# Moving the last step of the mLSTM head norms from GpSimd to VectorE

## The edit

The squares of a head become one ScalarE instruction for all four token blocks, without the sum (`head_squares`); the sum becomes a reduction on VectorE (`head_sums`). ScalarE still makes the root's first value (`head_roots`), now one head later. The Newton step and the scaling by the root move from GpSimd to VectorE (`normed_head`); the step is done by `newton`, which has three small instructions in a chain. GpSimd keeps the gate (`gated_head`) and the gains, each gain now inside the loop over heads, and the gate comes after two heads instead of three. In the loop VectorE does `head_sums` and `normed_head` ahead of `heads_out(h, 0)`; those of the last heads stand between the `mixed_low` operations behind the loop, normed heads 4 to 7 behind `heads_out(7, 1)`.

```diff
--- before.py
+++ after.py
@@ -513,7 +513,8 @@
         bc_in = [sem(f"bc_in{i}") for i in range(BC_RING)]
         l_qk, l_w, l_a, l_wm, l_o, l_h = sem("l_qk"), sem("l_w"), sem("l_a"), sem("l_wm"), sem("l_o"), sem("l_h")
         l_kq = sem("l_kq")
-        n_rs, n_h, n_tr = sem("n_rs"), sem("n_h"), sem("n_tr")
+        n_sq, n_sum, n_rs, n_h, n_tr, n_g = (
+            sem("n_sq"), sem("n_sum"), sem("n_rs"), sem("n_h"), sem("n_tr"), sem("n_g"))
         o_tr, o_cp, o_out = sem("o_tr"), sem("o_cp"), sem("o_out")
 
         block = ctx.enter_context(nc.Block())
@@ -821,36 +822,12 @@
 
             pool.wait_ge(gain_in, 16)
             pool.wait_ge(o_sig, 4)
-            heads_steps = [POOL_STEPS]
-
-            def pool_chain(ins):
-
-                heads_steps[0] += 1
-                ins.then_inc(gstep, 1)
-                pool.wait_ge(gstep, heads_steps[0])
-
-            def gains(h):
-
+            def gated_head(h):
                 hv = slice(h * P, (h + 1) * P)
-                pool_chain(nc.gpsimd.tensor_tensor(mo[:, :, hv], mo[:, :, hv],
-                                                   hgain[:, hv].rearrange("p (a c) -> p a c", a=1).to_broadcast([P, TB, P]),
-                                                   ALU.mult))
-
-            def normed_head(h):
-
-                mean, r, t = hnt[:, 4 * h:4 * h + 4], hrs[:, 4 * h:4 * h + 4], hnt[:, 32 + 4 * h:36 + 4 * h]
-                pool.wait_ge(n_rs, h + 1)
-                pool_chain(nc.gpsimd.tensor_scalar(mean, hstat[:, 4 * h:4 * h + 4], 1.0 / ML_V, EPS, ALU.mult, ALU.add))
-                pool_chain(nc.gpsimd.tensor_tensor(t, r, r, ALU.mult))
-                pool_chain(nc.gpsimd.tensor_tensor(t, t, mean, ALU.mult))
-                pool_chain(nc.gpsimd.tensor_scalar(t, t, -0.5, 1.5, ALU.mult, ALU.add))
-                pool_chain(nc.gpsimd.tensor_tensor(r, r, t, ALU.mult))
-                x = hs[:, :, h * P:(h + 1) * P]
-                pool_chain(nc.gpsimd.tensor_tensor(x, x, mo[:, :, h * P:(h + 1) * P], ALU.mult))
-                nc.gpsimd.tensor_tensor(x, x, r.rearrange("p (t o) -> p t o", o=1).to_broadcast([P, TB, P]), ALU.mult).then_inc(n_h, 1)
-
-            for h in range(ML_H // 2):
-                gains(h)
+                pool.wait_ge(n_sq, h + 1)
+                pool.wait_ge(gstep, POOL_STEPS + h + 1)
+                nc.gpsimd.tensor_tensor(hs[:, :, hv], hs[:, :, hv], mo[:, :, hv], ALU.mult).then_inc(n_g, 1)
+
             for h in range(ML_H):
                 for r in range(8 * h, 8 * h + 8):
                     d, j = r // 4 % 2, r % 4
@@ -859,14 +836,16 @@
                     sign = 1 if d == 0 else -1
                     nc.gpsimd.affine_select(out=diag, in_=diag, compare_op=ALU.is_ge, fill=0.0, base=0,
                                             pattern=[[sign, P]], channel_multiplier=-sign).then_inc(l_wm, 1)
-                if h < ML_H // 2:
-                    gains(h + ML_H // 2)
+                hv = slice(h * P, (h + 1) * P)
+                nc.gpsimd.tensor_tensor(mo[:, :, hv], mo[:, :, hv],
+                                        hgain[:, hv].rearrange("p (a c) -> p a c", a=1).to_broadcast([P, TB, P]),
+                                        ALU.mult).then_inc(gstep, 1)
                 if h in (0, 2, 4):
                     low(n + 11 + h // 2)
-                if h >= 3:
-                    normed_head(h - 3)
-            for h in range(ML_H - 3, ML_H):
-                normed_head(h)
+                if h >= 2:
+                    gated_head(h - 2)
+            gated_head(ML_H - 2)
+            gated_head(ML_H - 1)
             pool.wait_ge(n_h, ML_H)
             lows(AT["od_out"][0] + 1, AT["ff2_1"][0])
             gated_ffn(1)
@@ -1469,13 +1448,16 @@
                     :, 2 * d:2 * d + 2, 32 * d:32 * d + ML_H], ACT.Copy, scale=FOX_D ** -0.5).then_inc(r_cols, 1)
             act.wait_ge(r_cols, 2)
 
+            def head_squares(h):
+                act.wait_ge(l_h, 2 * h + 2)
+                if h >= 2:
+                    act.wait_ge(n_sum, h - 1)
+                nc.scalar.activation(hsq[h % 2][:].rearrange("p (t v) -> p t v", t=TB), hs[:, :, h * P:(h + 1) * P],
+                                     ACT.Square).then_inc(n_sq, 1)
+
+
             def head_roots(h):
-
-                act.wait_ge(l_h, 2 * h + 2)
-                for tb in range(TB):
-                    ins = nc.scalar.activation(hsq[h % 2][:, tb * P:(tb + 1) * P], hs[:, tb, h * P:(h + 1) * P], ACT.Square,
-                                               accum_out=hstat[:, 4 * h + tb:4 * h + tb + 1])
-                chain(ins)
+                act.wait_ge(n_sum, h + 1)
                 root = hrs[:, h * TB:(h + 1) * TB]
                 chain(nc.scalar.activation(root, hstat[:, h * TB:(h + 1) * TB], ACT.Ln, bias=eps, scale=1.0 / ML_V))
                 nc.scalar.activation(root, root, ACT.Exp, scale=-0.5).then_inc(n_rs, 1)
@@ -1512,12 +1494,20 @@
                 if h in (0, 2, 4, 6):
                     high(n + 11 + h // 2)
                 if h >= 2:
-                    head_roots(h - 2)
+                    head_squares(h - 2)
+                if h >= 3:
+                    head_roots(h - 3)
+            mixed_high(0)
+            mixed_high(1)
+            head_squares(ML_H - 2)
+            head_roots(ML_H - 3)
+            mixed_high(2)
+            mixed_high(3)
+            head_squares(ML_H - 1)
             head_roots(ML_H - 2)
-            for j in range(4):
-                mixed_high(j)
+            mixed_high(4)
             head_roots(ML_H - 1)
-            for j in range(4, KC):
+            for j in range(5, KC):
                 mixed_high(j)
             raw_norm(1, AT["od_out"][0], 1)
             gated_ffn(1)
@@ -2448,6 +2438,21 @@
                 ins.then_inc(l_h, 1)
                 dve.wait_ge(l_h, 2 * h + d + 1)
 
+            def head_sums(h):
+
+                dve.wait_ge(n_sq, h + 1)
+                nc.vector.tensor_reduce(hstat[:, h * TB:(h + 1) * TB], hsq[h % 2][:].rearrange("p (t v) -> p t v", v=ML_V), AX,
+                                        ALU.add).then_inc(n_sum, 1)
+
+            def normed_head(h):
+                mean, r, t = hnt[:, 4 * h:4 * h + 4], hrs[:, 4 * h:4 * h + 4], hnt[:, 32 + 4 * h:36 + 4 * h]
+                chain(nc.vector.tensor_scalar(mean, hstat[:, 4 * h:4 * h + 4], 1.0 / ML_V, EPS, ALU.mult, ALU.add))
+                dve.wait_ge(n_rs, h + 1)
+                chain(newton(r, mean, t))
+                dve.wait_ge(n_g, h + 1)
+                x = hs[:, :, h * P:(h + 1) * P]
+                nc.vector.tensor_tensor(x, x, r.rearrange("p (t o) -> p t o", o=1).to_broadcast([P, TB, P]), ALU.mult).then_inc(n_h, 1)
+
             def mixed_low(j):
                 low_op(Q0["od_mix"] + j, uL[:, j, :], ps[MIX_BANK[j]][:], uH[:, j, :])
 
@@ -2457,20 +2462,36 @@
                 keys_weighted(p)
             queries_decayed(0)
             for h in range(ML_H):
+                tail = h == ML_H - 1
                 for x in range(2 * TB):
                     decayed(8 * h + x)
                     if x == 7 and h in (0, 2, 4):
                         queries_decayed(h // 2 + 1)
                     if x == 3 and h:
                         heads_out(h - 1, 1)
+                if h >= 2 and not tail:
+                    head_sums(h - 2)
+                if h >= 3 and not tail:
+                    normed_head(h - 3)
                 heads_out(h, 0)
                 if h < 6:
                     take_values(V_FILL[0] + h, (h + 2) // 2, h % 2)
             mixed_low(0)
             mixed_low(1)
             heads_out(ML_H - 1, 1)
-            for j in range(2, KC):
-                mixed_low(j)
+            head_sums(ML_H - 3)
+            normed_head(ML_H - 4)
+            mixed_low(2)
+            mixed_low(3)
+            head_sums(ML_H - 2)
+            normed_head(ML_H - 3)
+            mixed_low(4)
+            head_sums(ML_H - 1)
+            normed_head(ML_H - 2)
+            mixed_low(5)
+            normed_head(ML_H - 1)
+            mixed_low(6)
+            mixed_low(7)
             n, b = AT["od_out"]
             residual_and_sums(b, "ff2_1", mcol(mod, 1, 2), raw=(Q0["ff2_1_raw"], hnH, hnL, mcol(modp, 1, 4)),
                               beside={5: lambda: shift_products(AT["ff2_1"][0], mcol(mod, 1, 3))})
```

## The computation

```python
def mlstm_mixer(h, w_in, conv_w, conv_b, gate_b, head_gain, w_out):
    ...
    h_fwd = mlstm_chunkwise(q, k, v, g[0, 0], jax.nn.log_sigmoid(g[0, 1]))
    h_bwd = flip(mlstm_chunkwise(flip(q), flip(k), flip(v), flip(g[1, 0]), flip(jax.nn.log_sigmoid(g[1, 1]))))
    hs = (h_fwd + h_bwd).transpose(0, 2, 1, 3).astype(h.dtype)
    hs = rms_norm(hs) * head_gain          # over the 128 values of each of 8 heads
    out = jax.nn.sigmoid(o).reshape(B, S, MLSTM_HEADS, MLSTM_V_DIM) * hs
    return out.reshape(B, S, MLSTM_V_WIDTH) @ w_out
```

## Where the time went without the edit

| | |
|---|---|
| median of 3 runs | 2047.65 us (2046.34 to 2048.01) |
| profiled execution, its own time | 2046.34 us |
| its span in the trace | 2044.6 us |
| TensorE (PE) busy | 2005.0 us, 98% |
| VectorE (DVE) busy | 1170.8 us, 57% |
| GpSimd (POOL) busy | 920.4 us, 45% |
| ScalarE (ACT) busy | 754.9 us, 37% |
| chain that ended last | PE 88%, DVE 6%, issue 2%, POOL 1%, ACT 1%, DMA 1% |
| mLSTM heads in the trace | about 1520 to 1640 us |

### Profiler output for the unedited kernel

The page is one execution under the profiler, slowest core; times in us unless marked ns, Lnnn a source line. Parts: engine busy times, 40 slices in busy tenths (PEclk is TensorE's granted clock), DMA queues, the critical chain, the costliest instruction groups (busy, mean ns, idle before and its releaser), DMA issues.

```text
span 2044.6 us, 25991 instructions
## 1 busy us (share of the span) xinstructions
PE 2005.0 (98%) x10107; PEld 1675.3 (82%) x10107; DVE 1170.8 (57%) x1860; ACT 754.9 (37%) x1099; POOL 920.4 (45%) x548
## 2 busy tenths in 40 slices
PE   8999899999999999999999999999999999999998
PEld 6877788988888888877788788888898888888887
DVE  6454666646888895688568878616674552111112
ACT  5344534333523223447552222225353444222121
POOL 3332424744444454445344444444544645444432
PEclk9999999999999999999999999999999999999999
DMA  4322202516578763231257777523352023332321
GB/s 150 105 83 84 78 2 93 175 62 145 144 188 200 186 167 103 83 125 35 58 143 184 193 189 182 144 88 98 104 147 78 27 83 103 103 98 89 102 93 72
DMA packets 229647, 234.47 MB, mean 115 GB/s; under 512 B 7035, under 2 KB 224468, under 8 KB 229404
## 3 DMA queue, kind: packets, MB, share of 16 engines
q1 hardware_dynamic: 229040, 232.78, 40.6%
q10 hardware_dynamic: 492, 0.12, 0.0%
HBM read 230.61 MB, written 2.26 MB: 114 GB/s over the span
## 4 chain that ended last, share of the span: by engine, by line
PE 88%; DVE 6%; issue 2%; POOL 1%; ACT 1%; DMA 1%; SPq 0%; DVEq 0%; ACTq 0%
PE ps L2501 22%; PE ps L2503 21%; PE ps L2502 21%; PE ps L2552 7%; PE ps L2557 4%; DVE adacc L2055 2%; PE ps L3007 1%; PE ps L3345 1%; POOL wL L695 1%; PE ps L2938 1%; PE ps L3383 1%; PE ps L2789 1%; PE ps L2968 1%; ACT wH L896 1%; DVE ssum L1548 1%
## 5 line engine op out<-in xcount | busy, mean ns | idle before, releaser
L695 POOL TENSOR_TENSOR wL<-raw,wH 128x1024 fp32r<-128x1024 f32 (+2 forms) x320 | 769.0, 2425 | 982.7 <-ACT wH L896 923.5
L896 ACT ACTIVATE wH<-raw 128x2048 fp32r<-128x2048 f32 (+2 forms) x160 | 300.6, 1879 | 431.3 <-PE ps L2503 329.4
L2501 PE MATMUL ps<-uH,wH 128*128 128x512 f32 x1088 | 426.0, 392 | 2.9 <-DVE uL L1598 0.9
L2503 PE MATMUL ps<-uH,wL 128*128 128x512 f32 x1088 | 424.1, 390 | 0.0
L2502 PE MATMUL ps<-uL,wH 128*128 128x512 f32 x1088 | 423.9, 390 | 0.0
L2055 DVE SCALAR_TENSOR_TENSOR adacc<-adaw,adab,adacc 128x256 f32<-128x256 f32 x372 | 307.9, 828 | 12.9
L2501 PE MATMUL ps<-hnH,wH 128*128 128x512 f32 x728 | 288.0, 396 | 1.9 <-DVE xT L1667 1.7
L2503 PE MATMUL ps<-hnH,wL 128*128 128x512 f32 x728 | 284.1, 390 | 0.0
L2502 PE MATMUL ps<-hnL,wH 128*128 128x512 f32 x728 | 283.6, 390 | 0.0
L2501 PEld LDWEIGHTS ps<-uH,wH 128*128 128x128 f32 x1088 | 204.4, 188 | 47.0 <-issue 3.4
L2503 PEld LDWEIGHTS ps<-uH,wL 128*128 128x128 f32 x1088 | 204.4, 188 | 42.5
(11 more groups left out here) (502 smaller groups left out, 3032.9 us busy)
## 6 DMA issues: line engine op xcount, KB each, us to landing
raw<-in_ffn_w_dram SPq DMA_DIRECT2D x60, 1024.0 KB, 5.4
adaw<-in_ada_w_dram SPq DMA_DIRECT2D x192, 256.0 KB, 7.1
raw<-in_w_dram SPq DMA_DIRECT2D x32, 1024.0 KB, 5.9
raw<-in_w_in_dram SPq DMA_DIRECT2D x14, 1024.0 KB, 5.4
raw<-in_od_w_in_dram SPq DMA_DIRECT2D x12, 1024.0 KB, 5.3
raw<-in_w_xkv_dram SPq DMA_DIRECT2D x16, 512.0 KB, 3.6
raw<-in_ffn_w_dram SPq DMA_DIRECT2D x8, 768.0 KB, 4.4
raw<-in_ev_w_in_dram SPq DMA_DIRECT2D x5, 1024.0 KB, 5.3
```

The costliest lines, as they stand in the source:

```text
L695: nc.gpsimd.tensor_tensor(wL[n % 2][:, k0:k1, 0:c], raw[n % 2][:, k0:k1, 0:c], wH[n % 2][:, k0:k1, 0:c].bitcast(F32), ALU.subtract).then_i ...
L896: nc.scalar.activation(wH[n % 2][:, 0:kc, 0:c], raw[n % 2][:, 0:kc, 0:c], ACT.Copy).then_inc(w_hi, 1)
L2501: nc.tensor.matmul(out_ap, wh, xh, start=first, stop=False)
L2503: return nc.tensor.matmul(out_ap, wl, xh, start=False, stop=last)
```

## Expected

TensorE was taken to bound the stage; waits for VectorE's longer queue, less idle time won, gave 1.2 + 1.0 + 3.0 - 0.3 = 4.9 us, hence 2052.3 us, range 2048.4 to 2055.5 us.

## Measured

New time over old: 1.0079, so slower.

The changed kernel took 2064.22 us (median of 4 runs, 2062.18 to 2064.60) beside 2047.78 us of the kernel before: ratio 1.0079, 95% interval 1.0063 to 1.0095, so it is 0.8% or about 16 us slower, well clear of the interval. A ratio here is an estimate from the single executions and need not be the quotient of the two medians. The direction was as forecast; the time lies above the range of 2048.4 to 2055.5 us.

A forecast was written before the change was run, and what follows sets the result against it.

The forecast's parts named there:

- 0.3 us of idle time: TensorE, 1564 to 1640 us: busy for 75.69 of 76.00 us, so work taken off GpSimd and ScalarE returns about 0.3 us at most.
- That nothing is won: Stage from 1564 to 1640 us: TensorE bounds it, so work taken from GpSimd and ScalarE gives back at most about 0.3 us.
- The three places: TensorE waits for VectorE's longer queue at head 4 (1.2 us), head 6 (about 1.0 us) and in the tail (3.0 us).
- those of head 7 in the first: Head 6's new VectorE work delays decays by 2.7 us; with 1.65 us slack, out_rows(7, 0) costs about 1.0 us.
- the transposes of head 4 in the tail: Tail: normed_head(4) on VectorE behind heads_out(7, 1) and a sum ends at 1630.8, against transposes starting at 1627.8; cost 3.0 us.
- The wait at head 4: Loop, head 4: VectorE's new work ends heads_out(4, 0) at 1596.4, but out_rows(4, 1) had started at 1595.2; cost 1.2 us.
- the estimate of 0.2 us for each small VectorE operation: VectorE's new work per head: small operations at 0.2 us each and 512-wide ones at 0.69 us, about 2.2 us in all.
- The clock: TensorE behind its waits: the forecast had no term for a slower clock and counted only the waits, 1.2, 1.0 and 3.0 us.

## Afterwards

### Why the prediction was right in direction and wrong in size

The prediction said that TensorE bounds this stage, that nothing could be won there, and that the sums, Newton steps and scalings moved into VectorE's queue would make it wait in three places, for 1.2, 1.0 and 3.0 us, less 0.3 us of idle time that could be won: 4.9 us in all, 2052.3 us. (Added to 2047.65 us this is 2052.55 us; no term says where the other 0.25 us went.) The changed kernel took 2064.2 us, 16.4 us more than before. The main cause is VectorE's new work standing in front of what TensorE needs, there lengthened by GpSimd's instructions, and a slow clock behind the waits.

**That nothing is won: right.** TensorE had been busy for 75.7 of 76 us of the stage; GpSimd's busy time fell by 14 us and ScalarE's by 6 us, without use.

**The three places: right, and two of the sizes.** TensorE waited before its output matmuls of head 4 in the second direction (out_rows(4, 1), which need heads_out(4, 0) from VectorE), before those of head 7 in the first (out_rows(7, 0)), and before the transposes of head 4 in the tail. out_rows(7, 0) waited 1.25 us (forecast 1.0) and the transposes waited 2.92 us (forecast 3.0).

**The wait at head 4: mis-sized, 5.1 us instead of 1.2.** The step that failed is the estimate of 0.2 us for each small VectorE operation. It holds where GpSimd is idle (0.16 us). But here GpSimd was making a weight unit's low part in two instructions of 2.35 us, and then its gate in 1.27 us. VectorE's 128x4 operations took 1.33, 2.28 and 1.19 us and each ended within 0.05 us of GpSimd's instruction under way: 4.80 us for three, where 0.5 us would have done. When the low part was cut into eight pieces, with nothing else changed, the longest fell from 2.28 to 0.67 us and TensorE's wait from 5.1 to 2.9 us. So a VectorE operation was not a bit slower, but late until the GpSimd instruction under way had ended, and the next one again, as GpSimd had started its next instruction in between. The Trainium skill, SBUF — State Buffer, section Who interferes with whom, says that a VectorE instruction with two inputs in SBUF contends with a GpSimd instruction that reads SBUF, and that the loser blocks for the whole instruction, while a reduction on trn2 never does; this trace agrees, with 2.28 us for a 128x4 product of two SBUF tensors and 0.69 us for the 512-wide sum, in the midst of the same GpSimd work. Two inputs were not needed, though: the first operation, a TENSOR_SCALAR with one tensor input, took 1.33 us beside the low part and 0.16 us with GpSimd idle.

**The clock: missed altogether, about 6 us.** The prediction took each wait at its own length and put nothing for the clock. Behind the wait of 5.1 us the granted clock was 0.50, which is 1.2 of 2.4 GHz, for 8 us, and behind the 2.9 us wait 0.53 for nearly 6 us. Ten matmuls that had taken 1.28 us took 2.49 us. With TensorE given transposes whose results nobody used during the two waits, and VectorE just as late, the clock stayed at 1.00, the time was 2056.3 us and the span fell by 6.3 us, from 2060.3 to 2054.0 us; 0.3 us of it is that TensorE began its first late piece of work at 1600.01 instead of 1600.28 us. The Trainium skill, TensorE: Matmul & The Clock Gate, section What's actually happening, says that the clock has these two levels and that recent work of TensorE decides which; the trace agrees, 0.50 and 1.00.

**The account.** Waits 5.1 + 1.25 + 2.9 = 9.3 us and clock 6.0 us make 15.3 us, and the spans differ by 15.7 us; the kernel before had a wait of 0.3 us in this stretch, so 0.4 to 0.7 us stays without a name. Of the waits, 5.3 us are near the forecast (1.2 + 1.25 + 2.9) and 3.9 us come from VectorE's wait for GpSimd. The main cause is VectorE's new work standing in front of what TensorE needs: with the loop's share moved behind heads_out(h, 0) and one norm of the tail moved forward, the same work on the same engines took 2051.6 us, 12.7 us less. In the new place the work also met less of GpSimd's: with the loop's share alone moved, the four small operations at head 4 took 1.75 us instead of 5.00 us. So place and hold-up go together in these 12.7 us and were not parted. That order left 4.7 us of waits: the 1.3 us before out_rows(7, 0) as before the move, and 1.4 and 2.0 us in new places. The squares and sums alone took 2050.7 us beside 2047.2 us, so the split between ScalarE and VectorE seems to have a price of its own. Of the 5.1 us between the two profiles 3.3 us were there before 1564 us and stay unexplained, and 1.8 us are a wait at head 7, because, by the timeline, the root came later and GpSimd's norm then delayed its masks.

**Left open.** After a wait of 2.9 us the clock fell in some places and not in others. The kernel with the low part in eight pieces has two waits of this length, before out_rows(4, 1) and before the transposes of head 4. The 6 us behind the first and behind the second (granted clock 0.55 and 1.00, the third figure from the end):

```profile
1598.00:1604.00 6.00, 5.96 (x24) 5.08 (x25) 3.46 (x13) 1.49 (x4) 4.38 (x10) 0.55 0.51 175
1638.00:1644.00 6.00, 6.00 (x31) 5.03 (x32) 5.72 (x16) 2.61 (x7) 1.30 (x1) 1.00 0.00 0
```

Behind the tail's wait of 2.9 us the clock was 0.53 for 5.7 us in the changed kernel, and 0.76 for 5.9 us in the kernel with only the loop's work moved. What decides between them was not settled. A clock that falls at some times and not at others would fit the spread of these kernels (2056.7 to 2063.5 us and 2052.9 to 2061.0 us, where the kernel with TensorE kept at work had 2055.3 to 2057.8 us). Nor was it settled why the kernel with squares and sums alone was late by 1.6 us at 1526 us, with a slow clock behind that, which made 3.3 us before the heads from 1564 us on.

### What to carry to other kernels

Where an engine is full, moving work off its idle neighbours wins nothing, and what counts is which queue stands in front of what the full engine needs: put the new work behind that, and check who then waits. Price a VectorE operation with two SBUF inputs by what GpSimd has under way, not by its size, and do not trust one with a single input unseen (the TENSOR_SCALAR was held up, the reduction was not): a chain of tiny ones can cost one GpSimd instruction each, as three did here. Count a wait of TensorE of some microseconds with the slow clock that may follow it.

### What the runs showed of the hardware

The sign of the contention could have been read before the change. In the kernel before, VectorE's products of a streamed weight with two more SBUF inputs, whose mean of 0.83 us looks harmless on the page, spread like this (count: minimum, median, maximum in ns):

```profile
L2055 DVE SCALAR_TENSOR_TENSOR adacc<-adaw,adab,adacc x372: 472/485/2729, 487.9 to 1310.8; 128x256 f32<-128x256 f32 x186
```

Around 490 us three such products took 1.53 us with GpSimd idle, and eight took 8.16 us when GpSimd made a low part from 496.52 to 501.58 us:

```profile
490.02 1.53 DVE L2055 SCALAR_TENSOR_TENSOR adacc<-adaw,adab,adacc 128x256 f32<-128x256 f32 x3
496.31 8.16 DVE L2055 SCALAR_TENSOR_TENSOR adacc<-adaw,adab,adacc 128x256 f32<-128x256 f32 x8
```

```profile
496.52 5.06 POOL L695 TENSOR_TENSOR wL<-raw,wH 128x1024 fp32r<-128x1024 f32 x2 [8.77 <-ACT wH L896]
```

GpSimd pays a little too: its eight masks took 2.46 us beside VectorE's Newton step and scaling and 2.01 us elsewhere, and the low part above took 5.06 us instead of 4.70. In eight pieces a low part took 6.01 us; how much of that is the finer cut and how much is VectorE was not parted. And a mean hides the hold-up: of the eight TENSOR_SCALARs of the changed kernel the shortest took 0.16 us and the longest 1.33 us.
